# Keys, values and conv inputs multiplied once in plain fp32 instead of in three split parts, with twelve weight slots

## The diff under test

The copies `w_hi`, `w_lo`, `h_hi`, `h_lo` and the steps on ScalarE and VectorE that make them are gone. TensorE multiplies each of these units once, as plain float32, from the ring and from one tile `h_in` of all frames, which VectorE writes straight from PSUM. The ring has twelve slots. Of the nine late tiles, four stay over the space of `h_in`, and five have space of their own.

```diff
-RING_RAW, RING_HI = 9, 3
-AHEAD = 3
+RING = 12
...
-SPLIT = ("ki", "k", "v", "cb", "ca")
...
+        h_in = sb("h_in", [P, KD, KEYS])
+        x_own, g_ffn, g_final = (sb(n, [P, 2, NU]) for n in ("x_own", "g_ffn_sb", "g_final_sb"))
+        h2, h2_own = sb("h2", [P, 2, NU]), sb("h2_own", [P, KD, T])
+        late = Region(at_h, 4 * KD * KEYS)
...
             def unit(n):
-                if name in SPLIT:
-                    hi, lo = w_hi[:, split_no[n] % RING_HI, :], w_lo[:, n % RING_RAW, :]
-                    pe.wait_ge(hi_ready, split_no[n] + 1)
-                    pe.wait_ge(lo_ready, split_no[n] + 1)
-                else:
-                    pe.wait_ge(raw_full[n % RING_RAW], 16 * (n // RING_RAW + 1))
+                raw = w_raw[:, n % RING, :]
+                pe.wait_ge(raw_full[n % RING], 16 * (n // RING + 1))
...
                 elif name == "k":
                     out = H[u][:, 0:KEYS]
                     for k in range(KD):
-                        w = slice(k * P, (k + 1) * P)
-                        mm(out, hi[:, w], h_hi[:, k, :], start=k == 0, stop=False)
-                        mm(out, hi[:, w], h_lo[:, k, :], start=False, stop=False)
-                        done = mm(out, lo[:, w], h_hi[:, k, :], start=False, stop=k == KD - 1)
+                        done = mm(out, raw[:, k * P:(k + 1) * P], h_in[:, k, :], start=k == 0, stop=k == KD - 1)
                 elif name in ("v", "ca", "cb"):
...
                         for out, g in groups:
-                            mm(out[:], h_hi[:, k, tok], hi[:, w], start=first, stop=False)
-                            mm(out[:], h_hi[:, k, tok], lo[:, w], start=False, stop=False)
-                            done = mm(out[:], h_lo[:, k, tok], hi[:, w], start=False, stop=last)
+                            done = mm(out[:], h_in[:, k, g * P:(g + 1) * P], raw[:, quarter(kk)],
+                                      start=start and kk == 0, stop=stop and kk == 3)
...
-            def high(n):
...
-                fn(w_hi[:, m % RING_HI, 0:width(n)], w_raw[:, n % RING_RAW, 0:width(n)], ACT.Copy).then_inc(hi_ready, 1)
...
-            def low(n):
...
-                v.tensor_tensor(w_lo[:, n % RING_RAW, 0:w], w_raw[:, n % RING_RAW, 0:w],
-                                w_hi[:, split_no[n] % RING_HI, 0:w].bitcast(f32), ALU.subtract).then_inc(lo_ready, 1)
...
             def scaled(m):
-                b = m % 4
+                b, g = m % 4, 1 - m // 4
                 dve.wait_ge(x_T, m + 1)
-                if m >= 2:
-                    dve.wait_ge(h_hi_ready, m - 1)
-                    dve.wait_ge(h_lo_ready, m - 1)
-                v.tensor_tensor(h_f[:, m % 2], bank[X_BANKS[b]][:].rearrange("p (k t) -> p k t", t=P),
+                v.tensor_tensor(h_in[:, 4 * b:4 * b + 4, g * P:(g + 1) * P], bank[X_BANKS[b]][:].rearrange("p (k t) -> p k t", t=P),
                                 G_MIX[:, 4 * b:4 * b + 4].unsqueeze(2).broadcast_to([P, 4, P]), ALU.mult).then_inc(h_scaled, 1)
```

More of the change, by code:

```diff
@@ L62, in build @@
 def build(nc, a, o):
-    f32, f32r = mybir.dt.float32, mybir.dt.float32r
+    f32 = mybir.dt.float32
     ALU, ACT = mybir.AluOpType, mybir.ActivationFunctionType
@@ L89, in build @@
     end = {x[:2]: n for n, x in enumerate(units) if x[2] == x[3] - 1}
-    split_units = [n for n, x in enumerate(units) if x[0] in SPLIT]
-    split_no = {n: m for m, n in enumerate(split_units)}
     after = [[] for _ in range(N)]
@@ L268, in __call__ @@
                 return t
[L270 to L273, removed]
+        w_raw = sb("w_raw", [P, RING, UNIT])
         ident, ones, fold = sb("ident", [P, P]), sb("ones", [P, P]), sb("fold", [P, P])
@@ L298, in build @@
         at_h = place[0]
[L299 to L302, removed]
+        h_in = sb("h_in", [P, KD, KEYS])
+        x_own, g_ffn, g_final = (sb(n, [P, 2, NU]) for n in ("x_own", "g_ffn_sb", "g_final_sb"))
+        h2, h2_own = sb("h2", [P, 2, NU]), sb("h2_own", [P, KD, T])
+        late = Region(at_h, 4 * KD * KEYS)
         m_own = late("m_own", [P, KD, T])
         mc = late("mc", [P, 2, NU])
-        x_own = late("x_own", [P, 2, NU])
         x1 = late("x1", [P, 2, NU])
[L307 to L310, removed]
         act = late("act", [P, 2, 8, T])
@@ L341, in build @@
         junk = first("junk", [P, D])
-        h_f = first("h_f", [P, 2, 4, P])
         diag = first("diag", [P, 2, P])
@@ L368, in sem @@
             return sems[name]
-        raw_full = [sem(f"raw_full{s}") for s in range(RING_RAW)]
-        hi_ready, lo_ready, units_used = sem("hi_ready"), sem("lo_ready"), sem("units_used")
+        raw_full = [sem(f"raw_full{s}") for s in range(RING)]
+        units_used = sem("units_used")
         x_in = [sem("x_in0"), sem("x_in1")]
@@ L376, in build @@
         x_squared, x_std, x_rstd, x_T = sem("x_squared"), sem("x_std"), sem("x_rstd"), sem("x_T")
-        h_scaled, h_hi_ready, h_lo_ready, h_own_ready = (
-            sem(n) for n in ("h_scaled", "h_hi_ready", "h_lo_ready", "h_own_ready"))
+        h_scaled = sem("h_scaled")
         kiw_copied, ki_T_done, ki_var, ki_std, ki_read, ki_done, kiT_done, kiT_ready = (
@@ L433, in load_unit @@
             def load_unit(n):
-                if n >= RING_RAW:
-                    sp.wait_ge(units_used, n - RING_RAW + 1)
-                sp.dma_start(w_raw[:, n % RING_RAW, 0:width(n)], weights(n)).then_inc(raw_full[n % RING_RAW], 16)
+                if n >= RING:
+                    sp.wait_ge(units_used, n - RING + 1)
+                sp.dma_start(w_raw[:, n % RING, 0:width(n)], weights(n)).then_inc(raw_full[n % RING], 16)
             def load_keys(p):
                 if p < 3:
-                    sp.wait_ge(h_lo_ready, 8)
+                    sp.wait_ge(h_scaled, 8)
                 else:
@@ L481, in _ @@
                 sp.dma_start(x_tok[:, t, :], a["x_keys"][t * P:(t + 1) * P, :]).then_inc(x_in[t], 16)
-            for n in range(N + RING_RAW + 1):
+            for n in range(N + RING + 1):
                 if n < N:
                     load_unit(n)
-                if n > RING_RAW:
-                    for step, arg in after[n - RING_RAW - 1]:
+                if n > RING:
+                    for step, arg in after[n - RING - 1]:
                         if step in steps:
@@ L572, in unit @@
                 name, i, u, cnt = units[n]
-                raw = w_raw[:, n % RING_RAW, :]
-                if name in SPLIT:
-                    hi, lo = w_hi[:, split_no[n] % RING_HI, :], w_lo[:, n % RING_RAW, :]
-                    pe.wait_ge(hi_ready, split_no[n] + 1)
-                    pe.wait_ge(lo_ready, split_no[n] + 1)
-                else:
-                    pe.wait_ge(raw_full[n % RING_RAW], 16 * (n // RING_RAW + 1))
+                raw = w_raw[:, n % RING, :]
+                pe.wait_ge(raw_full[n % RING], 16 * (n // RING + 1))
                 if name == "k":
@@ L586, in unit @@
                     for k in range(KD):
[L587 to L591, removed]
+                        pe.wait_ge(h_scaled, 5 + k // 4)
+                        done = mm(B[0][0:NKI, 0:KEYS], raw[:, k * NKI:(k + 1) * NKI], h_in[:, k, :],
+                                  start=k == 0, stop=k == KD - 1)
                 elif name == "k":
@@ L602, in unit @@
                         k = u * 4 + kk
-                        w = quarter(kk)
                         for out, g in groups:
-                            tok = slice(g * P, (g + 1) * P)
-                            first, last = start and kk == 0, stop and kk == 3
-                            mm(out[:], h_hi[:, k, tok], hi[:, w], start=first, stop=False)
-                            mm(out[:], h_hi[:, k, tok], lo[:, w], start=False, stop=False)
-                            done = mm(out[:], h_lo[:, k, tok], hi[:, w], start=False, stop=last)
+                            done = mm(out[:], h_in[:, k, g * P:(g + 1) * P], raw[:, quarter(kk)],
+                                      start=start and kk == 0, stop=stop and kk == 3)
                 elif name in ("q", "ga", "gb", "co", "ao", "o", "down"):
@@ L619, in unit @@
                         pe.wait_ge(act_ready, i + 1)
-                    own = {"co": s_own, "ao": o_own, "o": m_own, "down": act[:, i % 2]}.get(name, h_own)[:, u, :]
+                    own = {"co": s_own, "ao": o_own, "o": m_own, "down": act[:, i % 2]}.get(name, h_in[:, :, KEYS - T:KEYS])[:, u, :]
                     out = B if name in ("ao", "down") else A
@@ L637, in unit @@
                 elif name == "qi" or i < FF_CHUNKS:
-                    own, out = {"qi": (h_own, A[0]), "gate": (h2_own, H[0]), "up": (h2_own, H[1])}[name]
+                    own, out = {"qi": (h_in[:, :, KEYS - T:KEYS], A[0]), "gate": (h2_own, H[0]), "up": (h2_own, H[1])}[name]
                     if name == "qi":
-                        pe.wait_ge(h_own_ready, u // 2 + 1)
+                        pe.wait_ge(h_scaled, u // 2 + 1)
                     elif name == "gate" and i == 0:
@@ L820, in _ @@
```

(7 more changed lines are left out.)

## What the kernel has to compute

```python
def _pre_mix(x, g_mix, w_in, ...):
    h = _rms_norm(x, g_mix)
    z = h @ w_in
    a, b, q, k, v, qi, ki, wi, ga, gb = jnp.split(z, SPLIT_POINTS, axis=-1)
    u = a * jax.nn.sigmoid(b)
    ...
# per query: scores of a small indexer, top-k keys, softmax attention over them -> o
# per channel: causal depthwise conv (31 taps) over u, LayerNorm, silu         -> conv
def _post_mix(...):
    c = jax.nn.silu(_layer_norm(conv_pre, ...)) @ w_conv_out
    a = attn_o @ w_attn_out
    m = jax.nn.sigmoid(ga) * c + jax.nn.sigmoid(gb) * a
    x = x + m @ w_out
    h = _rms_norm(x, g_ffn)
    return x + (jax.nn.silu(h @ w_gate) * (h @ w_up)) @ w_down
```

## The kernel as it stood

| | |
|---|---|
| Times of three runs | 944.56, 998.65, 958.39 us; median 958.39 |
| Span of the profiled execution (slowest core) | 939.6 us (cores 927.5 to 939.6) |
| Mean granted TensorE clock, by core | 0.973 to 0.982 |
| Busy: PE, PEld, DVE, ACT, POOL | 731.1, 360.2, 192.3, 155.1, 118.7 us |
| DMA | 300.78 MB, mean 320 GB/s; the queue of the weights 95.4% of 16 engines' span |
| Chain of waits | DMA 51%, PE 45%, DVE 2%, ACT 1% |

### Its profile

One profiled execution on the slowest core, in us unless ns is written; L12 is line 12 of the kernel. 1 busy time (PEld: TensorE's weight loads), 2 busy tenths in 40 slices (PEclk: granted clock), 3 DMA queues, 4 the chain that ended last, 5 costly groups with the idle time before them and its releaser, 6 DMA issues.

```text
span 939.6 us, 8674 instructions; the slowest of 8 cores (927.5 to 939.6 us)
## 1 busy us (share of the span) xinstructions
PE 731.1 (78%) x3641; PEld 360.2 (38%) x3641; DVE 192.3 (20%) x279; ACT 155.1 (17%) x177; POOL 118.7 (13%) x132
## 2 busy tenths in 40 slices
PE   3969999699999999999776766676666666566665
PEld 3756557376667666655221211111111111111311
DVE  3433563335454313231010100000000000000001
ACT  4312213254353311242000200000000000000000
POOL 0000000000999991000000000000000000000000
PEclk9979999799999999999999999999999999999999
DMA  8999999689999999998999999999999999999993
GB/s 273 306 333 341 301 318 321 218 266 340 338 338 339 322 337 314 334 301 274 307 339 349 344 332 344 342 345 333 345 346 336 335 345 344 329 341 344 341 331 118
DMA packets 47667, 300.78 MB, mean 320 GB/s; under 512 B 7535, under 2 KB 10095, under 8 KB 12045
## 3 DMA queue, kind: packets, MB, share of 16 engines
q1 hardware_dynamic: 46765, 299.66, 95.4%
q10 hardware_dynamic: 864, 0.57, 0.2%
HBM read 298.49 MB, written 1.71 MB: 320 GB/s over the span
## 4 chain that ended last, share of the span: by engine, by line
DMA 51%; PE 45%; DVE 2%; ACT 1%; issue 1%; ACTq 0%; SPq 0%; DVEq 0%
DMA w_raw<-in_w_down 14%; DMA w_raw<-in_w_gate 14%; PE A L628 10%; DMA w_raw<-in_w_up 8%; PE B L628 4%; PE H L607 4%; PE H L596 3%; PE H L609 3%; PE H L608 3%; PE H L597 3%; PE H L598 3%; DMA kT<-in_cache_kT 3%; DMA w_raw<-in_w_gate_last 3%; DMA w_raw<-in_w_down_last 3%; DMA w_raw<-in_w_o 3%; DMA w_raw<-in_w_ao 2%
## 5 line engine op out<-in xcount | busy, mean ns | idle before, releaser
L646 PE MATMUL H<-w_raw,h_own 128*64 128x512 f32 x640 | 157.4, 616 | 89.2 <-DMA w_raw<-in_w_up 46.9
L983 DVE TENSOR_TENSOR w_lo<-w_raw,w_hi 128x2048 fp32r<-128x2048 f32 (+1 forms) x49 | 114.7, 2349 | 30.6 <-ACT w_hi L804 30.4
L646 PEld LDWEIGHTS H<-w_raw,h_own 128*64 128x64 f32 x640 | 39.6, 138 | 205.5 <-DMA w_raw<-in_w_up 82.4
L628 PE MATMUL B<-w_raw,act 128*64 128x512 f32 x320 | 78.7, 616 | 40.3 <-DMA w_raw<-in_w_down 40.3
L804 ACT ACTIVATE w_hi<-w_raw 128x2048 fp32r<-128x2048 f32 (+1 forms) x49 | 92.7, 1895 | 57.4 <-DMA w_raw<-in_w_k 30.4
L628 PE MATMUL A<-w_raw,h_own 128*64 128x512 f32 x384 | 91.0, 603 | 0.0
L520 POOL TENSOR_TENSOR tap<-u_all,conv_w_sb 128x256 f32<-128x256 f32 x62 | 56.4, 911 | 237.0 <-DVE u_all L1121 232.1
L596 PE MATMUL H<-h_hi,w_hi 128*128 128x256 f32 x256 | 74.4, 291 | 2.6 <-issue 2.6
L597 PE MATMUL H<-h_lo,w_hi 128*128 128x256 f32 x256 | 72.8, 284 | 0.0
L598 PE MATMUL H<-h_hi,w_lo 128*128 128x256 f32 x256 | 72.7, 284 | 0.0
L1223 DVE SCALAR_TENSOR_TENSOR hid<-H,rstd,silu_t 128x512 f32<-128x512 f32 (+1 forms) x6 | 4.2, 706 | 331.3 <-PE H L646 289.1
(11 more groups left out here) (198 smaller groups left out, 572.0 us busy)
## 6 DMA issues: line engine op xcount, KB each, us to landing
w_raw<-in_w_gate SPq DMA_DIRECT2D x40, 1024.0 KB, 26.1
w_raw<-in_w_up SPq DMA_DIRECT2D x40, 1024.0 KB, 26.0
w_raw<-in_w_down SPq DMA_DIRECT2D x40, 1024.0 KB, 26.0
w_raw<-in_w_k SPq DMA_DIRECT2D x16, 1024.0 KB, 9.2
w_raw<-in_w_q SPq DMA_DIRECT2D x16, 1024.0 KB, 11.9
w_raw<-in_w_v SPq DMA_DIRECT2D x16, 1024.0 KB, 8.5
w_raw<-in_w_ga SPq DMA_DIRECT2D x16, 1024.0 KB, 8.9
w_raw<-in_w_ao SPq DMA_DIRECT2D x16, 1024.0 KB, 9.6
```

What stands on the lines that cost most here:

```text
L628: done = mm(out[j][halves[h], :], own, raw[:, quarter(2 * j + h)], start=start and name != "down", stop=stop and name != "down")
L646: done = mm(out[halves[h], :], own[:, 2 * u + kk, :], raw[:, quarter(2 * kk + h)], start=start and kk == 0, stop=stop and kk == 1)
L983: v.tensor_tensor(w_lo[:, n % RING_RAW, 0:w], w_raw[:, n % RING_RAW, 0:w], w_hi[:, split_no[n] % RING_HI, 0:w].bitcast(f32), ALU.subtract) ...
```

## Expected

The prediction took TensorE to bound about 80 to 430 us and the weight stream the part from 447 us. It summed 72 - 8 - 20 - 12 = +32 us, took half, +16 on 948, for 964 us, 8 in 10 between 932 and 1000.

## Timing with the edit

The edit cost 4.1% of the run time.

The changed kernel takes 988.3 us (median; the kernel before 948.5 us, each over five runs). The ratio is 1.041, with a 95% interval of 1.035 to 1.048; it leaves out the executions in which some cores were granted a lower clock, as the one of 1068.8 us with the change (0.90 to 0.91 on four cores). That is 40 us slower, where +16 us was forecast for the likeliest case. The profiled execution spans 985.2 us on its slowest core, against 939.6 us.

The account below looks back on a forecast made before the run.

Parts of the forecast that it names:

- the likeliest case: Whole kernel: half of the net +32 us, so +16 us on a level of 948, forecast as 964 us.
- What bounds the kernel: Whole kernel: TensorE bounds it from about 80 to 430 us, the weight stream from 447 us on.
- The work taken off VectorE and ScalarE is hardly on the path: ScalarE and VectorE: 207 us of work goes, but the path runs there only in short waits.
- Plain matmuls cost more than three rounded ones: Key, value and conv units: plain matmul 0.92 us against 0.69 for three split ones, 72 us more TensorE work.
- Some 8 us of it would hide behind the stream near the start: Near the start: some 8 us of the 72 us more TensorE work hides behind DMA.
- About 20 us of waits would go: TensorE: a key cache transfer no longer holds it through the low parts, and two or three small waits go, about 20 us.
- some 6 us lost to matmuls at the lower clock: After VectorE's wait for a key cache transfer: TensorE loses some 6 us at the lower clock, part of the 20 us.
- Twelve slots let the stream run ahead by some 12 us: End of the heavy part: about ten of twelve slots are full, four units or 12 us of stream already paid.
- Half of the sum taken off: Whole kernel: more waits may close, so half of the net +32 us is taken, +16.
- The sum before it, +32 us: Whole kernel: 72 - 8 - 20 - 12 = +32 us at most, before halving.
- the stated range: Whole kernel's time: 8 in 10 between 932 and 1000 us.
- The strongest way to the other side: Plain matmuls cost no more than three parts, waits go, the stream sets the end near 915 us; faster by over 2%: 0.14.

## Looking back

### Why the prediction was wrong

The main cause of the result is the TensorE work of the plain matmuls, in a stage that TensorE bounds. Put alone into the kernel before, they took it from 948.6 to 994.2 us, +45.6 us; taking the splitting work away as well gave 989.9 us, another 4.3 off; three more slots gave 988.3 us, another 1.6 off, which is within the spread. The other way round, the changed kernel with three rounded matmuls in place of each plain one took 944.5 us, 43.8 us less.

A unit is 1 MB of weights; key, value and conv units are the heavy ones, which were split. The heavy stage goes from the second key unit to the end of the last value unit: 56.0 to 437.0 us before, 67.4 to 492.6 us after, 44.2 us longer. Point by point:

- **What bounds the kernel: right.** TensorE was read as the limit from about 80 to 430 us, and the weight stream after that. In the heavy stage TensorE is busy for 97% of the time before and 98% after, and the DMA share fell from 0.95 to 0.84.
- **The work taken off VectorE and ScalarE is hardly on the path: right.** 213 us of their busy time went, and with it 4.3 us.
- **Plain matmuls cost more than three rounded ones: the mechanism was right, the size too large.** The prediction doubled the 0.23 us of a record that fills half of the array, and so put +72 us on the heavy units. A value unit takes 7.06 against 5.80 us, a key unit 7.10 against 5.83, a conv unit 3.53 on average (3.43 and 3.63) against 3.00. Over the 15 key, 16 value and 16 conv units of the heavy stage that is 19 + 20 + 8.5 = 48 us, 24 less. A plain record that fills the array takes 0.441 us (7.06 / 16), a little less than twice 0.23, and the old units took 5.80 and 5.83 us instead of the 5.6 that the spacing of their matmuls gave.
- **Some 8 us of it would hide behind the stream near the start: wrong, and with the opposite sign.** This is the step that failed most. VectorE must copy the first new key into the cache tile, which waits for the first cache load; its normalisation of the indexer keys, on which TensorE waits, stands behind that copy. The load is issued when TensorE has used the first units, and so queues behind a ring of weight loads: it landed after 20.3 us with nine slots, after 35.8 with twelve. TensorE stood idle for 18.6 us before the second key unit, against 6.6 us. The unit started 11.4 us later on the slowest core (8.9 by the medians of all cores), and TensorE, the limit from there on, didn't make it up: with these loads put further ahead the kernel took 979.6 us, 8.7 less.
- **About 20 us of waits would go: mostly wrong.** The prediction held that the load of the fourth key pair stops TensorE through the subtraction that makes the low parts. The trace of before had TensorE waiting 8.6 us for the exponential of the scores, whose score step on VectorE stands behind the copy that waits for the load, and only 0.7 us more for the subtraction. The change left that order, and TensorE still waited 7.8 us there. The "some 6 us lost to matmuls at the lower clock" were misread too: the conv unit behind the wait took 5.45 us (178.60 to 184.05, granted clock 0.50) against 3.00, so 2.5 us, and after the change the same unit took 5.74 against 3.43. All that closed in the heavy stage is worth 48 - 44.2 = 4 us. With the copy moved behind the score step the kernel took 980.2 us.
- **Twelve slots let the stream run ahead by some 12 us: right in kind, and about in size.** The rest of the span after the heavy stage shrank by 10.0 us on the slowest cores and by 4.6 us in the medians of all cores; in the changed kernel it was 15 us longer with nine slots than with twelve, and 8.7 us in the medians. The same slots delayed the first cache load, which the prediction did not count, and so they won next to nothing in all.
- **Half of the sum taken off "as more waits may close": no row stood behind this.** The sum before it, +32 us, was nearer to the measured +40 us than the +16 forecast. By the terms as measured the sum is 48 - 4 + 11.4 - 10 = 45.4 us, against 45.6 between the two profiled spans.

That +32 came near was in part luck: the cost was 24 us too high, and the three credits together (8, 20 and 12 us, where -11.4, 4 and 10 were measured) 37 us too high. The measured time also lies inside the stated range, but near its slow end, and the halving took the forecast further off.

The strongest way to the other side (plain matmuls no dearer than three rounded ones, and a time near 915 us, for which no sum was given) was far from what happened; even with the old matmuls' price in the changed kernel it takes 944.5 us. In the heavy stage of that run TensorE was busy for 97% of the time and the DMA share was 0.96 at 318 GB/s, so little could be won there by work taken off other engines.

### What to carry to other kernels

Count the price of an operand type on the engine that bounds the stage before counting what the change takes off the idle ones: here one plain float32 matmul cost 1.2 times three rounded ones, and 213 us of freed work on other engines returned 4 us. Before a ring is made longer, look for small loads that share its queue: each further slot stands ahead of them, and the reader of one may hold, through its engine's order, steps that don't need it. Before a wait is booked as won, look for a second path to the same release: here two steps hung on one late load, and only the cheaper one was removed. When a stage has two limits that are almost equal, lengthening one of them is paid in full, and work taken off neither returns little.

### What the runs showed of the hardware

- A plain float32 matmul is two records, and a record takes 0.441 us at 512 columns (7.06 us / 16) and 0.222 us at 256 (7.10 / 32), with 128 stationary columns: a matmul of 512 columns is 0.88 us. One in the rounded type starts 0.233 us after the last, and a whole value unit of 24 takes 5.80 us, 0.24 each. The ratio of plain to rounded is 3.65. The Trainium skill, "FP8 and Floating Point Precision", section "TensorE Precision Notes", has true FP32 as four passes through the array, the products of high and low parts in all four pairs. The three-part split leaves one of these out. Four passes against three would be a third more; this case shows 22% more, since a rounded matmul of one pass takes 0.24 us of its unit and a quarter of a plain one 0.22. No run here shows where that difference comes from.
- Two records with 64 stationary columns each, in the two halves of the array, take as long as one with 128: sixteen records of a 64-column pair of units last 3.58 us, 0.224 us each, or 0.447 us a pair, against 0.441.
- The same cache load of 256 KB a pair, on the queue of the weights, took 35.8 us from issue to landing with twelve slots, 26.2 us in the changed kernel with nine, 20.3 us in the kernel before with nine (issued 3 us later), and 28.0 us when issued ahead of units 10 to 12. At the 2.9 us a unit of the feed-forward (26.0 / 9), nine and twelve units ahead of it make 26 and 35 us, as an estimate. That is what a queue served in the order of issue gives. By the Trainium skill, "DMA: Bandwidth & Descriptors", section "Queues, rings and completion order", an engine consumes the descriptors of one ring in ring order; the traces agree.
- After 18.6 us without work TensorE was granted 0.50 of its full clock from 67.4 to 72.0 us and 0.95 from 72.0 to 77.0 us (its two levels are 1.2 and 2.4 GHz), and the key unit of that time took 9.52 us instead of 7.10. After the wait near 191 us a conv unit took 5.74 us instead of 3.43. Before the change it was the same: 8.43 us for the second key unit (56.01 to 64.44) instead of 5.83, and 5.45 us for the conv unit instead of 3.00. Each long wait of TensorE thus cost 2.3 to 2.6 us more than itself.
